# Two pairs of score banks in an attention stage, and the order scores, transposes, values

## The edit

There are two pairs of score banks, 4 and 5 for even units and the last one, 2 and 3 for odd units, and the scores of a unit wait for the exponentials of the unit two back instead of one back (the last unit keeps the one before). At a stop TensorE makes scores, then transposes, then values. ScalarE copies the transposes before it takes the value products; VectorE finds the maximum of the new unit first and divides the unit before that one afterwards. The last three query slots run through a new function, `query_slot`, half by half in the banks 0 and 1, and VectorE evacuates each half by itself (`query_evac`); query sums and their way back go to the banks 1 and 0. The parts of the output projection are laid anew between the last units. Left out below: `scores`, `exps`, `less_max` and `unit_views` write and read `score_bank(i)` for the constant 4, and the semaphores `out_done` and `out_added` of layer 0, which were at 12 and 8 by then, are named `part_done` and `part_evac` and counted on.

```diff
@@ -259,6 +259,10 @@
 
             return (7 * s + n) % 8 if s < 3 else (5, 6, 7, 4, 5, 6, 7)[n]
 
+        def score_bank(i):
+
+            return 4 if i % 2 == 0 or i == UNITS - 1 else 2
+
         def LO(p):
             return Z[:, 4 + p, 0:T]
 
...
@@ -364,6 +368,7 @@
             return 6 if L == 1 else 4
 
         AO = N_IN + N_OUT + MLP + N_QKV
+        PART_DONE, PART_EVAC = 3 * N_OUT, 8
         block = ctx.enter_context(nc.Block())
 
         def sequencer(eng, s):
...
@@ -1299,16 +1304,16 @@
                 for m in range(2):
                     for t in range(5):
                         at = 10 * m + 2 * t
-                        last = mm(PS[:, 2, at:at + 2], SC[:, m, t * P:(t + 1) * P], BD[:, 0:P:64], start=True, stop=True)
+                        last = mm(PS[:, 1, at:at + 2], SC[:, m, t * P:(t + 1) * P], BD[:, 0:P:64], start=True, stop=True)
                 last.then_inc(qk_sum, 1)
 
             def query_back(p):
 
                 pe.wait_ge(qk_inv, 2 * p + 2)
                 if p < 3:
-                    pe.wait_ge(unit_evac, unit0("qkv") + 2 * p + 7)
+                    pe.wait_ge(part_evac, PART_EVAC + 2 * p + 2)
                 for a in range(2):
-                    last = mm(PS[:, 0 if p < 3 else 3, a * P:(a + 1) * P], SPL[:, a * P:(a + 1) * P], IDN, start=True, stop=True)
+                    last = mm(PS[:, 0 if p < 3 else 1, a * P:(a + 1) * P], SPL[:, a * P:(a + 1) * P], IDN, start=True, stop=True)
                 last.then_inc(qk_spread, 1)
 
             def scores(i):
...
@@ -1317,8 +1322,11 @@
                 if i == 0:
                     pe.wait_ge(vw_ready, NCH + NB)
                     pe.wait_ge(kv_ready, 2)
-                else:
+                elif i == UNITS - 1:
                     pe.wait_ge(sm_exp, i)
+                elif i > 1:
+                    pe.wait_ge(sm_exp, i - 1)
+                bank = score_bank(i)
                 if t < 4:
                     pe.wait_ge(unit_evac, unit0("qkv") + 2 * kv + 6)
                     for c in range(2):
...
@@ -1378,28 +1386,55 @@
                 last.then_inc(pv_done, 1)
 
             def attend(i):
+                scores(i)
+                if i >= 2:
+                    transposes(i - 2)
                 if i >= 3:
                     values(i - 3)
-                if i >= 2:
-                    transposes(i - 2)
-                scores(i)
 
             def gap(p, n):
-                if n == 48:
-                    pe.wait_ge(qk_rms, p + 3)
+                if n == 90:
+                    query_back(p)
                 if n not in GAPS:
                     return
                 q = KV_UNITS * p + GAPS.index(n)
                 if n == GAPS[0]:
                     query_sums(p)
-                if n == GAPS[3]:
-                    query_back(p)
-                if n == GAPS[4]:
-                    pe.wait_ge(qs_ready, p + 1)
                 if q > 0:
                     attend(q - 1)
 
-            def ao_part(j, ks):
+            def query_slot(p):
+
+                s0, i, u0 = stages["qkv"][0], 3 + p, unit0("qkv")
+                r = (s0 + i) % 2
+                wh, wl = [x[:, r].rearrange("p (k c) -> p k c", k=KT) for x in (WH, WL)]
+                pe.wait_ge(w_split, 2 * (s0 + i + 1))
+                for j in range(2):
+                    wc = slice(j * P, (j + 1) * P)
+                    for h in range(2):
+                        if j == 0 and h == 0:
+                            if p == 0:
+                                pe.wait_ge(unit_evac, u0 + 5)
+                            else:
+                                pe.wait_ge(part_evac, PART_EVAC + 2 * p)
+                                pe.wait_ge(qs_ready, p)
+                        elif j == 0:
+                            pe.wait_ge(unit_evac, u0 + 2 * i)
+                            pe.wait_ge(qk_rms, p + 3)
+                        elif h == 0:
+                            pe.wait_ge(part_evac, PART_EVAC + 2 * p + 1)
+                        else:
+                            pe.wait_ge(unit_evac, u0 + 2 * i + 1)
+                        out, cols = PS[:, h, 0:HALF], slice(h * HALF, (h + 1) * HALF)
+                        for k in range(KT):
+                            mm(out, wh[:, k, wc], XH[:, k, cols], start=(k == 0), stop=False)
+                            mm(out, wh[:, k, wc], XL[:, k, cols], start=False, stop=False)
+                            last = mm(out, wl[:, k, wc], XH[:, k, cols], start=False, stop=(k == KT - 1))
+                            if k == KT - 1:
+                                last.then_inc(part_done if h == 0 else unit_done, 1)
+                            gap(p, 48 * j + 24 * h + 3 * k + 3)
+
+            def ao_part(j, ks, hs=(0, 1)):
 
                 s0 = stages["ao"][0]
                 wh = WH[:, s0 % 2].rearrange("p (k c) -> p k c", k=KT)
...
@@ -1407,7 +1442,7 @@
                 wc = slice(j * P, (j + 1) * P)
                 for k in ks:
                     pe.wait_ge(o_lo, KV_UNITS * (k // 2 + 1))
-                    for h in range(2):
+                    for h in hs:
                         out, cols = PS[:, 2 * j + h, 0:HALF], slice(h * HALF, (h + 1) * HALF)
                         mm(out, wh[:, k, wc], XHB[:, k, cols], start=(k == 0), stop=False)
                         mm(out, wh[:, k, wc], XLB[:, k, cols], start=False, stop=False)
...
@@ -1421,30 +1456,33 @@
                 slot("qkv", 2, 2, XH, XL, KT, between=lambda n: value_rows(0, NCH if n == 48 else 0))
                 value_rows(NCH, NCH + NB)
                 for p in range(3):
-                    slot("qkv", 3 + p, 3 + p, XH, XL, KT, between=lambda n: gap(p, n))
+                    query_slot(p)
                 pe.wait_ge(w_split, 2 * AO + 2)
-                ao_part(0, (0, 1))
+                pe.wait_ge(part_evac, PART_EVAC + 6)
+                pe.wait_ge(qs_ready, 3)
+                ao_part(0, (0, 1), (0,))
                 query_sums(3)
                 attend(14)
-                ao_part(0, (2, 3))
+                ao_part(0, (2, 3), (0,))
                 query_back(3)
                 attend(15)
-                pe.wait_ge(qk_rms, 6)
                 pe.wait_ge(qs_ready, 4)
+                ao_part(0, (0, 1), (1,))
+                attend(16)
+                ao_part(0, (2, 3), (1,))
+                attend(17)
+                ao_part(0, (4, 5))
+                attend(18)
+                pe.wait_ge(sm_exp, UNITS - 2)
                 ao_part(1, (0, 1))
-                attend(16)
+                attend(19)
                 ao_part(1, (2, 3))
-                attend(17)
-                ao_part(0, (4,))
-                attend(18)
-                ao_part(0, (5,))
-                attend(19)
                 values(17)
+                transposes(18)
                 ao_part(1, (4,))
-                transposes(18)
                 values(18)
+                transposes(19)
                 ao_part(1, (5,))
-                transposes(19)
                 values(19)
                 ao_part(0, (6, 7))
                 ao_part(1, (6, 7))
...
@@ -1967,7 +2005,7 @@
                 act.wait_ge(qk_sum, p + 3)
                 if p > 0:
                     act.wait_ge(qk_inv, 2 * p)
-                fn(KN[:, :], PS[:, 2, 0:20], ACT.Sqrt, bias=prm_col("eps_q")).then_inc(qk_rms, 1)
+                fn(KN[:, :], PS[:, 1, 0:20], ACT.Sqrt, bias=prm_col("eps_q")).then_inc(qk_rms, 1)
 
             def value_rows(lo, hi):
                 for n in range(lo, hi):
...
@@ -2029,12 +2067,12 @@
                     p, n = q // KV_UNITS, q % KV_UNITS
                     if n == 0 and p < 4:
                         query_root(p)
+                    if n == 4 and p < 3:
+                        square(5 + 2 * p)
+                    if q >= 3:
+                        transposed(q - 3)
                     if q >= 4:
                         out_high(q - 4)
-                    if q >= 3:
-                        transposed(q - 3)
-                    if n == 4 and p < 3:
-                        square(5 + 2 * p)
                     if q >= 1:
                         exps(q - 1)
                     if n == 2 and p < 3:
...
@@ -2919,6 +2957,15 @@
                 dst = Q[:, tile] if tile < 8 else (KR[:, tile - 8] if tile < 10 else VP[:, tile - 10, CH:CH + T])
                 tt(h2(dst), halves(2 * (j % 2)), h2(RSTD), M).then_inc(unit_evac, 1)
 
+            def query_evac(p, j, h):
+
+                tile, cols = QKV_TILES[6 + 2 * p + j], slice(h * HALF, (h + 1) * HALF)
+                if h == 0:
+                    dve.wait_ge(part_done, PART_DONE + 2 * p + j + 1)
+                else:
+                    dve.wait_ge(unit_done, unit0("qkv") + 6 + 2 * p + j + 1)
+                tt(Q[:, tile, cols], PS[:, h, 0:HALF], RSTD[:, cols], M).then_inc(part_evac if h == 0 else unit_evac, 1)
+
             def dup_keys():
 
                 dve.wait_ge(qk_ready, 2)
...
@@ -2945,13 +2992,13 @@
```

(46 more changed lines are left out.)

## The computation

```python
def attn_prompt(x, g_norm, p):
    q, k, v = qkv_heads(x, g_norm, p)       # rms_norm(x) @ w_qkv; 16 query heads, 4 key heads of 64, each RMS-normed
    ...
    s = jnp.einsum('bnqkgd,bnskd->bnkgqs', qc, kb) * SCALE     # a chunk of 64 frames reads itself and the chunk before
    ...
    pr = sink_softmax(s, valid, sink)
    o = jnp.einsum('bnkgqs,bnskd->bnqkgd', pr, vb).reshape(bsz, t, N_HEADS * HEAD_DIM)
    y = x + o.astype(x.dtype) @ p['w_out']

def sink_softmax(s, valid, sink):
    s = jnp.where(valid, s, -jnp.inf)
    m = jnp.maximum(jnp.max(s, axis=-1, keepdims=True), sink)
    e = jnp.exp(s - m)
    return e / (jnp.sum(e, axis=-1, keepdims=True) + jnp.exp(sink - m))
```

## The kernel as it stood

| | before |
|---|---|
| median of 3 runs | 1546.32 us (1546.19 to 1557.38) |
| the profiled execution: its time, its span | 1556.06 us, 1554.3 us |
| TensorE busy (matmul) | 1488.8 us, 96% |
| VectorE busy | 1097.0 us, 71% |
| ScalarE busy | 474.1 us, 30% |
| GpSimd busy | 424.1 us, 27% |
| mean granted TensorE clock | 0.979 of full |

### Profiler output for the unedited kernel

How to read it: one execution, slowest core, us unless ns; L and a number is a source line. 1 busy time by engine, 2 the same in 40 slices (tenths; PEclk the granted TensorE clock), 3 DMA queues, 4 the chain that set the end, 5 groups by cost and what they waited for, 6 DMA issues and landing times.

```text
span 1554.3 us, 34031 instructions
## 1 busy us (share of the span) xinstructions
PE 1488.8 (96%) x14104; PEld 1422.0 (91%) x14104; DVE 1097.0 (71%) x1805; ACT 474.1 (30%) x994; POOL 424.1 (27%) x263
## 2 busy tenths in 40 slices
PE   6999889998999999999999999988999999999999
PEld 6999777787899999999999998876999999999999
DVE  6998866674657865956947965664669669569487
ACT  4011364345113303313214313653233132141131
POOL 0000100002333344333333322210433433333432
PEclk9999899999999999999999999997999999999999
DMA  8452340002224344443443563222344444444433
GB/s 335 159 159 88 133 120 18 10 11 79 97 103 163 141 146 147 137 164 127 155 157 140 191 190 113 89 89 85 128 146 143 156 156 143 162 133 156 150 134 114
DMA packets 54897, 204.65 MB, mean 132 GB/s; under 512 B 22432, under 2 KB 24736, under 8 KB 36384
## 3 DMA queue, kind: packets, MB, share of 16 engines
q1 hardware_dynamic: 25776, 102.37, 18.9%
q0 software_dynamic: 12528, 82.84, 15.7%
q10 hardware_dynamic: 16480, 17.78, 3.6%
HBM read 193.26 MB, written 11.55 MB: 132 GB/s over the span
## 4 chain that ended last, share of the span: by engine, by line
PE 69%; DVE 12%; ACT 4%; issue 3%; DMA 1%; POOL 1%; DVEq 0%; POOLq 0%; ACTq 0%
PE PS L1477 8%; PE PS L1478 8%; PE PS L1479 8%; PE PS L1492 7%; PE PS L1494 7%; PE PS L1493 7%; PE PS L736 2%; PE PS L738 2%; PE PS L737 2%; PE PS L818 2%; ACT EEA L1990 1%; PE PS L1262 1%; PE PS L811 1%; PE PS L1264 1%; PE PS L1266 1%
## 5 line engine op out<-in xcount | busy, mean ns | idle before, releaser
L1477 PE MATMUL PS<-XH,WH 128*128 128x320 f32 x960 | 297.1, 310 | 2.6 <-POOL WL L593 1.8
L1478 PE MATMUL PS<-XL,WH 128*128 128x320 f32 x960 | 296.6, 309 | 0.0
L1479 PE MATMUL PS<-XH,WL 128*128 128x320 f32 x960 | 296.6, 309 | 0.0
L593 POOL TENSOR_TENSOR WL<-WR,WH 128x2048 fp32r<-128x2048 f32 x32 | 148.1, 4629 | 174.6 <-DMA WH<-in_w 174.6
L582 POOL TENSOR_TENSOR WL<-WR,WH 128x512 fp32r<-128x512 f32 x96 | 139.5, 1477 | 168.4 <-DMA WH<-in_w 73.9
L1477 PEld LDWEIGHTS PS<-XH,WH 128*128 128x128 f32 x960 | 180.2, 188 | 3.4 <-issue 3.3
L1478 PEld LDWEIGHTS PS<-XL,WH 128*128 128x128 f32 x960 | 180.2, 188 | 0.1
L1479 PEld LDWEIGHTS PS<-XH,WL 128*128 128x128 f32 x960 | 180.2, 188 | 0.0
L1492 PE MATMUL PS<-HB,WH 128*128 128x320 f32 x512 | 158.5, 310 | 2.7 <-DVE X L2857 1.7
L1493 PE MATMUL PS<-HB,WH 128*128 128x320 f32 x512 | 158.2, 309 | 0.0
L1494 PE MATMUL PS<-HB,WL 128*128 128x320 f32 x512 | 158.2, 309 | 0.0
(11 more groups left out here) (490 smaller groups left out, 3612.6 us busy)
## 6 DMA issues: line engine op xcount, KB each, us to landing
WR<-in_w SPq DMA_DIRECT2D x87, 1024.0 KB, 4.9
WH<-in_w POOLq DMA_DIRECT2D x54, 1024.0 KB, 5.5
WH<-in_w POOLq DMA_DIRECT2D x32, 768.0 KB, 4.7
X<-in_xT SPq DMA_DIRECT2D x16, 320.0 KB, 7.3
out<-X ACTq DMA_DIRECT2D x8, 320.0 KB, 2.2
x_spill<-X ACTq DMA_DIRECT2D x7, 320.0 KB, 2.3
X<-x_spill ACTq DMA_DIRECT2D x7, 320.0 KB, 5.7
u_rows<-UF ACTq DMA_DIRECT2D x4, 320.0 KB, 4.2
```

What stands on the lines that cost most here:

```text
L593: nc.gpsimd.tensor_tensor(WL[:, r], WR[:, r], WH[:, r].bitcast(F32), ALU.subtract).then_inc(w_split, 2)
L1477: mm(out, wh[:, k, wc], XH[:, k, cols], start=(k == 0), stop=False)
L1478: mm(out, wh[:, k, wc], XL[:, k, cols], start=False, stop=False)
L1479: last = mm(out, wl[:, k, wc], XH[:, k, cols], start=False, stop=(k == KT - 1))
```

## Timing with the edit

New time over old: 0.994, so faster.

| | before | after |
|---|---|---|
| median | 1551.1 us of 15 runs (1546.14 to 1557.38) | 1541.67 us of 15 runs (1536.92 to 1543.95) |
| ratio, with its 95% interval | | 0.994 (0.9928 to 0.9951) |
| the profiled execution: its time, its span | 1556.06 us, 1554.3 us | 1542.70 us, 1541.0 us |
| mean granted TensorE clock in it | 0.979 | 0.984 |

The kernel became faster by 0.6%, which is 1551.1 x 0.006 = 9.3 us, between 7.6 and 11.2 us by the interval. The three runs that were known of the kernel before had a median of 1546.32 us; fifteen have 1551.1 us.

What follows compares the result with a forecast made beforehand. TensorE was taken to bound the attention stage only in part, with a ceiling of about 20 us from idle and lowered clock. Savings of 6 + 6 + 2 = 14 us gave a forecast of 1532 us, range 1521 to 1543.

Steps and rivals of the forecast that it cites:

- The banks as the reason: Attention stage: one pair of score banks makes scores wait for the previous unit's exponentials; two pairs should remove the score waits.
- The wait that stays: Way back of the last query sums: the 3.5 us wait on VectorE, beside an unmoved GpSimd split, stays.
- The idle term: Attention, 1020 to 1080 us: 6 of TensorE's 11.1 us of idle time counted as saved.
- The clock term: 6 of 8.8 us of clock given back, in the last stretch above all, and 2 us in the query slots before.
- its 14 us: Whole predicted saving: 6 us idle, 6 us clock and 2 us in the query slots, expected to come through to the end.
- The terms of the stretch, 6 and 6 us: Attention, 1020 to 1080 us: 6 us of idle saved and 6 us of clock given back, above all in the last stretch.
- the clock's 2 us in the query slots: Query slots before the last attention stretch: 2 us of clock given back.
- The rival of the prediction: Query slots on two banks: a pause like the 4.18 us one hits each of three, tail gains nothing; 1559 us.

## Looking back

### Why the prediction was right in its direction and too large

**The main cause.** TensorE stood still and ran at half clock in the last six units of attention, and the change shortened this stretch, from the first part of the output projection to the end of its first slot, from 51.4 us (mean of three executions, 50.7 to 52.4) to 41.4 us (one execution). Idle time went from 9.8 us (mean of 8.7, 9.5 and 11.1) to 4.4 us, and what the half clock cost (busy time times the share of the clock that was not granted) from 10.3 us (mean of 9.9, 10.3 and 10.8) to 5.1 us. These 10.0 us agree with the measured gain of 9.3 us (7.6 to 11.2). Two kinds of waits of TensorE went: those of the scores on the exponentials, from 3.2 us (mean of 2.6, 3.4 and 3.5) to 0.4 us, and those of the value products at the end of the chain of the last units, from 2.4 us to nothing.

**What of the change does it.** No single line. With the scores made to wait again for the exponentials of the unit directly before, the kernel took 1543.84 us, ratio to before 0.9955 (0.9939 to 0.9971); with TensorE's old order at each stop 1543.41 us, 0.9945 (0.9922 to 0.9968); both overlap the 0.994 (0.9928 to 0.9951) of the whole change. With the whole order of the softmax put back on all engines, and the new laying of the projection's parts and the slots by halves kept, it took 1546.27 us, 0.9972 (0.9959 to 0.9985): the order as a whole is worth about 5 us beside that laying. There the scores waited 3.2 us again, the value products 0.6 us. With the parts laid as before (and so one pair of score banks again for the last units) and the new order kept it took 1543.57 us, 0.9953 (0.9935 to 0.997), and there the value products waited 2.4 us as before, the scores 1.8 us. So the new order, with its looser wait of the scores, takes away the scores' waits and the new laying those at the end of the chain. The query slots by halves were in all these kernels and VectorE's later division was not put back by itself: what either is worth is not shown.

**The banks as the reason: too narrow.** The prediction took the one pair of score banks as what fills the gaps. The scores' waits did go, from 3.5 us (1.8 and 1.7) in the trace that it had to 0.4 us. With the wait put back they returned with 2.5 us (2.1 and 0.4), but the stretch grew by 0.6 us only, from 41.4 to 42.0 us: idle time 2.1 us up, half clock 1.7 us down in that execution. With TensorE's old order at a stop put back alone the scores did not wait in the stretch: so it is the looser wait that takes their waits away. With the rest of the change in place these runs resolve no gain of the second pair's looser wait; alone in the kernel before it was not tried. And the waits at the end of the chain, 2.4 us, went by the laying and not by the banks.

**The wait that stays: right.** The prediction held that TensorE's wait ahead of the last `query_back`, the way back of the inverse norms of the queries, 3.5 us in the profile it had, would stay, since VectorE pauses beside a split on GpSimd (the low part of a slot's weights, some 4.5 us). After the change it is 1.9 us; in two more executions of the kernel before it was 2.0 and 1.9 us, so the change did nothing to it. With that split held back until the way back was done, the wait was gone, the pause of VectorE moved along with the split and ended with it to 0.02 us, and the transposes waited 2.8 us on VectorE instead, at 1542.58 us. The Trainium skill (SBUF — State Buffer, section "Who interferes with whom") says that a VectorE instruction with two inputs in SBUF contends with a GpSimd instruction that reads SBUF, and that the order of issue decides which of two blocks. The trace agrees: a multiplication of four columns with both inputs in SBUF, started 1.66 us behind the split, took 2.89 us where others take 0.16.

**The idle term: right in size.** Counted were 6 us of idle saved in the stretch; by the means above it was 9.8 - 4.4 = 5.4 us.

**The clock term: right in the stretch, of the wrong sign in the slots.** Counted were 6 us given back by the clock in the stretch; by the means it was 10.3 - 5.1 = 5.2 us. In the query slots the prediction counted 2 us more. There the half clock took 5.1 us after the change, against 3.4, 3.4 and 1.7 us in three executions of the kernel before, and 3.4 us in each of five variants that keep the slots by halves: in no trace did the change give clock back there. What the slots gained came from idle time, 0.7 us against 3.0, 3.7 and 5.4 us: they went from 92.5 us (mean of 92.0, 92.8 and 92.8) to 91.0 us. The Trainium skill (TensorE: Matmul & The Clock Gate, section "What's actually happening") says that the point at which the clock changes varies from run to run of one kernel. The traces show more than that: what the slots of one kernel lost to it varied between 1.7 and 3.4 us.

**The steps that failed.** The forecast was 1532 us, the measured median 1541.67 us. Of the 9.7 us between them 1551.1 - 1546.32 = 4.8 us are the base: the prediction took its 14 us off the median of three runs, though it had read them from another execution, of 1556.06 us, and fifteen runs have 1551.1 us. That was bad luck in part: two of the three were among the fastest four of the fifteen. Of the other 4.9 us, 14 - 9.3 = 4.7 are the size of the sum. The terms of the stretch, 6 and 6 us, measured 5.4 and 5.2 us; the term that had its mechanism wrong is the clock's 2 us in the query slots, where the clock took more and less idle time brought 1.5 us. Stretch and slots together became 10.0 + 1.5 = 11.5 us shorter in the traces, of which the times show 9.3 (7.6 to 11.2); what lies outside the stretch varies by 6.6 us in three traces of the kernel before (1495.3 to 1501.9), so where the rest went stays open. The execution that the sum was read from was slow mostly there: its stretch was 1.0 us over the mean of the three.

The rival of the prediction, that the slots on two banks would pay a pause each and end at 1559 us, did not come. The pauses of VectorE were there, 4.76, 2.47 and 2.06 us in the three slots, but TensorE waited only 0.7 us in the slots for VectorE's evacuation.

### What to carry to other kernels

Where an engine waits at many places of one stretch, read from the list of waits which piece of a change takes away which wait: here the times of most variants overlapped, while the scores' waits (3.2 us) went with the order and those at the end of the chain (2.4 us) with the laying. Gains of variants that share a third piece must not be added up: the order with the old laying brought 7.3 us, the laying with the old order 4.3 us, both of them with the slots by halves, and all together 9.3. Read idle time and the cost of the lower clock as one sum, since they trade places from one execution to the next (21.0, 19.5 and 19.8 us in all, idle alone 11.1, 8.7 and 9.5). Compare a stretch that two traces share by its own length, and check it against the times of many runs. Before a forecast, get the base from enough runs: three gave 1546.32 us, fifteen 1551.1.

### What the runs showed of the hardware

To leave out 76 of 80 small matmuls, 8.6 us of TensorE's time by their durations, changed the time by 1.2 us, which the intervals do not tell from nothing (0.9905 to 0.9958 against 0.9928 to 0.9951): TensorE came earlier to waits on VectorE, which stood beside a split on GpSimd, and its clock fell to 0.5, which is 1.2 GHz of 2.4, behind the idle time instead of behind the small matmuls.

The clock fell to 0.5 also where TensorE was busy without a gap, 2 to 4 us behind the start of each of the four bursts of 20 matmuls of two columns in the one trace of the kernel after. The first of them there, and the clock in windows of 1 us:

```profile
949.18 2.29 PE L1307 MATMUL PS<-CS,SC 128*128 128x2 f32 x20
```
```profile
951.00:952.00 1.00, 1.00 (x9) 1.00 (x9) 0.18 (x1) 0.47 (x2) 0.00 (x0) 1.00 0.53 179
952.00:953.00 1.00, 1.00 (x8) 1.00 (x7) 0.96 (x2) 1.00 (x1) 0.93 (x1) 0.81 0.15 42
953.00:954.00 1.00, 1.00 (x6) 1.00 (x5) 1.00 (x1) 0.09 (x1) 1.00 (x1) 0.50 0.07 24
```

In the three traces of the kernel before it did so behind two, two and one of the three bursts in the query slots, so a burst is not always followed by a fall. Why it falls there no run shows.

24 throwaway matmuls in a wait kept the clock at full behind them, in a stretch of 47.2 us instead of 50.7 to 52.4 (one trace), and the median of ten runs did not move (ratio 1.0002, 0.9989 to 1.0015). The same code outside that stretch took 1495.3 to 1501.9 us in three executions of the kernel before.
